# Eight-core hybrid decoder layer: near squares moved behind the key stage, earlier columns, reordered mixer steps, another warm-up

## The chip, the cores and the metric

The kernel runs on all 8 cores of one Trainium2 chip. The metric is the device time of the slowest core in microseconds (us); lower is better. Engines are named TensorE (PE in the rows, PEld for its weight loads), VectorE (DVE), ScalarE (ACT), GpSimd (POOL) and SyncE (SP, which issues most transfers).

## The reference

One decoder layer, batch 1, 1024 tokens, model width 1024, float32:

```
h = rmsnorm(x, norm1_g)
q, k, v, gate_b, gate_c, u = split(h @ w_in)      # 512 columns each, 8 heads of 64
attn = dilated sliding-window attention (three windows, ALiBi bias) of q, k, v
y = gate_b * causal_conv3(gate_c * u)
x = x + concat(group_rmsnorm(attn), group_rmsnorm(y)) @ w_out
h = rmsnorm(x, norm2_g)
up = causal_conv3(h @ ffn_up);  x = x + (silu(gate) * val) @ ffn_down
out = rmsnorm(x, final_norm_g)
```

The RMS norms need the sum of squares of each token over the 1024 channels; the kernel gets it as squares on ScalarE, sums over the channel tiles on VectorE, and a matmul with a matrix of 1/1024 on TensorE.

## The kernel before

Each core computes 128 tokens of the output. Channels lie on the partitions, in KT = 8 tiles of 128; the 512 attention channels make NJ = 4 tiles. The 256 *near* tokens (its own and those before them) get projected keys and values; all *far* tokens (772 columns of x, the tensors `xc`) are never projected: the queries are turned instead, by a product with the key weights, and multiplied with x itself.

The order on TensorE up to the context is written out by hand:

- *Warm-up*: `WARM_UP` = 12 float32 products of `mean_all` with itself (two matmul instructions each), whose result nobody reads.
- *Keys*: `keys_tile(k)` for eight tiles. Weights and x are split into a high and a low fp32r part, so each tile has twelve matmuls of 256 columns. ScalarE makes the high parts (`wk_hi`, `h_hi`, order by `X_WITH`), VectorE the low ones (`wk_lo`, `h_lo`). The near squares (`sq_near`) and their sums stand in the same loops; behind key tile `SS_AFTER` = 6 TensorE multiplies the split sum (`sum_hi`, `sum_lo`) into bank 4, and ScalarE makes `rstd`, the reciprocal roots.
- *Values*: `values_tile(k)` for eight tiles, six matmuls of 512 columns each, from `wv_hi` and `wv_lo`. VectorE's program there is: splits of tiles 0 to 3, wait for `rstd_ready`, eight `h_own` (the normalised own tokens), four `keys` scaled, splits of tiles 4 to 7. GpSimd copies `rstd` to four places as soon as it is ready.
- *Mixer*: the list of `mixer_steps`. ("p", what, j) is a projection tile (q, c, u or b) through the ring of banks 2 and 3; ("qt", n) a turned query, scaled out of PSUM by ScalarE and VectorE, half each; ("squares", k), ("sumfar",) and ("ssfar",) the far squares, their split sum and its matmuls; ("near", i) and ("far", n) the scores; logits, exp and soft the softmax of block n on VectorE, ScalarE, VectorE; ("tp", n) its transposes on TensorE; halo, halologits, softh and tph the same for the two tokens ahead; ("cst", j) the statistics of y. Every engine goes through this list in order and does what of each step is its own.

Then come the context, the output projection and the gated MLP. SyncE issues the loads in program order with waits between: x and key weights, value weights, the four query weights, `params`, then (the keys full) `w_turned`, two further weights, and (the roots ready) the five `xc` loads. The weights of a projection go to a ring of slots (`load_w`), which waits for the slot's last user.

Of the kernel before, what the change touches and what calls it, by code (L numbers as in the profile page):

```python
# [6 lines left out]
F32 = mybir.dt.float32  # L7
# [28 lines left out]
SPLIT_LAG = 1  # L36
WARM_UP = 12
WV_PARTS = 4
SS_AFTER = 6
X_WITH = ((0,), (1,), (2, 3), (4, 5), (6, 7), (), (), ())  # L40
X_LOADS = ((1, 2), (2, 4), (4, 8))
FIRST_SET, SECOND_SET = (0, 1, 6, 7), (2, 3, 4, 5)
# [16 lines left out]
def mixer_steps(NJ, KT):  # L59

    q = [("p", "q", j) for j in range(NJ)]
    c, u, b = ([("p", what, j) for j in range(NJ)] for what in "cub")
    squares = [("squares", k) for k in range(KT)]
    soft = lambda n: [("logits", n), ("exp", n), ("soft", n)]
    steps = q + [("qt", n) for n in range(2 * KT)]
    steps += [*squares[0:2], c[0], *squares[2:6], u[0], *squares[6:8], ("sumfar",)]
    steps += [("near", 0), ("far", 0), ("far", 1), ("near", 1), ("far", 2), ("ssfar",), ("far", 3),
              *soft(0), *soft(1), b[0], ("tp", 0), *soft(2), c[1], ("tp", 1), *soft(3), u[1], ("tp", 2),
              ("near", 2), ("far", 4), ("tp", 3), *soft(4), ("far", 5), b[1], *soft(5), ("tp", 4), ("cst", 0),
              ("near", 3), ("halo",), ("far", 6), ("halologits",), c[2], ("tp", 5), *soft(6), ("far", 7), u[2], *soft(7), ("tp", 6),  # L70
              b[2], ("softh",), c[3], ("tp", 7), ("tph",), ("cst", 1), u[3], b[3], ("cst", 2)]
    return steps


# [65 lines left out]
def build_program(nc, head_d, xn, xc, xk, wt, wv, wk, wa, wb, wd, params_d, gf, bias_d, halo_bias_d, out):  # L140
# [43 lines left out]
    with ctx:  # L184
# [96 lines left out]
        def x_near(k):  # L281
            return head[:, 0:NEAR] if k == 0 else x_rest[:, k - 1, :]
# [128 lines left out]
        @block.sync  # L411
        def _(sp):
            def load_x(n):
                tiles = slice(X_LOADS[n][0] - 1, X_LOADS[n][1] - 1)
                sp.dma_start(x_rest[:, tiles, :], xn[:, tiles, :]).then_inc(x_in[n], 16)

            def load_wk(k):
                sp.dma_start(wk_raw[:, k, :], wk[k]).then_inc(wk_in[k], 16)

            def load_wv(n):  # L420
                sp.dma_start(wv_raw[:, wv_tiles(n), :], wv[:, wv_tiles(n), :]).then_inc(wv_in[n], 16)

            def load_w(n):
                before = w_before[n]
                if before is not None:
                    sp.wait_ge(ring_full, number[w_tiles[before]] + 1)
                elif n == W_EARLY + n_mix - W_EARLY:
                    sp.wait_ge(score_full, BLOCKS)
                    sp.wait_ge(ring_full, number["halo",] + 1)
                elif n == n_mix + W_RING - W_EXTRA:  # L430
                    sp.wait_ge(ctx_full, len(units))
                use = w_tiles[n]
                tile = wa[w_place[use[1:]]] if use[0] == "p" else wb[n - n_mix]
                sp.dma_start(w_slot(n), tile).then_inc(w_in[w_slots[n]], 16)

            def load_xc(n):
                tiles = (slice(0, 2), slice(2, 4), slice(4, 5), slice(5, 6), slice(6, KT))[n]
                dst = (xc_a[:, 0:2, :], xc_a[:, 2:4, :], xc_b[:, :, :], xc_d[:, :, :], xc_c[:, :, :])[n]
                sp.dma_start(dst, xc[:, tiles, :]).then_inc(xc_in[n], 16)

            def load_wd(i):
                if i >= WD_RING:
                    sp.wait_ge(wd_made, i - WD_RING + 1)
                sp.dma_start(wd_raw[:, i % WD_RING, :], wd[i]).then_inc(wd_in[i % WD_RING], 16)

            sp.dma_start(head[:], head_d).then_inc(head_in, 16)
            load_x(0)
            load_wk(1)
            load_x(1)
            load_wk(2)  # L450
            load_wk(3)
            load_x(2)
            for k in range(4, KT):
                load_wk(k)
            for n in range(WV_PARTS):
                load_wv(n)
            for n in range(NJ):
                load_w(n)
            sp.dma_start(params[:], params_d).then_inc(params_in, 16)
            sp.wait_ge(k_full, NJ)  # L460
            sp.dma_start(w_turned[:], wt).then_inc(wt_in, 16)
            load_w(NJ)
            load_w(NJ + 1)
            sp.wait_ge(rstd_ready, 1)
            for n in range(5):
                load_xc(n)
            sp.wait_ge(qt_full, 2 * KT)
            sp.dma_start(bias[:], bias_d).then_inc(bias_in, 16)
            sp.wait_ge(cleared, FIRST_CLEARED + 1)
            sp.dma_start(halo_prob[0:HALO * LOT, :], halo_bias_d).then_inc(halo_in, 16)  # L470
            for n in range(NJ + 2, NJ + 7):
                load_w(n)
            sp.wait_ge(far_split, 1)
            for n in range(2):
                tiles = slice(n * (GROUPS - 1), (n + 1) * (GROUPS - 1))
                sp.dma_start(x_far[:, tiles, :], xk[:, tiles, :]).then_inc(x_far_in[n], 16)
                if n == 0:
                    load_w(NJ + 7)
            for n in range(NJ + 8, n_mix + W_RING):
                load_w(n)  # L480
            sp.wait_ge(pv_full, NJ)
            loaded = n_mix + W_RING
            for i in range(NI):
                load_wd(i)
                for n in range(loaded, min(W_RING + n_mix + 2 * (i + 1), len(w_tiles))):
                    load_w(n)
                    loaded = n + 1
                if i == 4:
                    sp.dma_start(gf_row[:], gf.partition_broadcast(P)).then_inc(gf_in, 16)
            sp.wait_ge(result_ready, 1)  # L490
            sp.dma_start(out[:, 0:DVE_OUT], result[:, 0:DVE_OUT]).then_inc(stored, 16)
            sp.wait_ge(stored, 32)
# [53 lines left out]
        def _(act):  # L546
# [30 lines left out]
            for k in range(KT):  # L577
# [6 lines left out]
                for x in X_WITH[k]:  # L584
                    act.wait_ge(*x_load(x))
                    act.activation(h_hi[:, x, :], x_near(x), ACT.Copy, scale=g1[:, x:x + 1]).then_inc(h_hi_made, 1)
                    if x >= 3:
                        act.wait_ge(ss_summed, x - 2)
                    act.activation(sq_near[:, 0 if x == 0 else 1 + x % 2, :], x_near(x), ACT.Square).then_inc(x_squared, 1)
                if k == len(X_WITH) - 3:  # L590
                    act.wait_ge(ss_summed, KT - 1)
                    act.activation(sum_hi, sq_near[:, 0, :], ACT.Copy).then_inc(ss_hi_made, 1)
            split_wv(0)
            split_wv(1)
            act.wait_ge(consts, ALL_CONSTS)
            act.wait_ge(ss_full, 1)
            rsqrt(rstd[:, 0:NEAR], banks[4][:, 0:NEAR], rstd_ready, eps[:, 0:1])
            for k in range(2, KT):
                split_wv(k)
            act.wait_ge(v_full, 1)  # L600
            act.activation(V[:, 0, :], banks[6][:, :], ACT.Copy).then_inc(v_by_act, 1)
# [140 lines left out]
        def _(dve):  # L742
# [19 lines left out]
            for k in range(KT):  # L762
# [9 lines left out]
                for x in X_WITH[k]:  # L772
                    dve.wait_ge(h_hi_made, x + 1)
                    dve.scalar_tensor_tensor(out=h_lo[:, x, :], in0=x_near(x), scalar=g1[:, x:x + 1],
                                             in1=h_hi[:, x, :].bitcast(F32), op0=ALU.mult, op1=ALU.subtract).then_inc(h_made, 1)
                    if x >= 1:
                        dve.wait_ge(x_squared, x + 1)
                        if x >= 2:
                            dve.wait_ge(ss_summed, x - 1)
                        dve.tensor_tensor(sq_near[:, 0, :], sq_near[:, 0, :], sq_near[:, 1 + x % 2, :], ALU.add).then_inc(ss_summed, 1)  # L780
                if k == len(X_WITH) - 3:
                    dve.wait_ge(ss_hi_made, 1)
                    dve.tensor_tensor(sum_lo, sq_near[:, 0, :], sum_hi.bitcast(F32), ALU.subtract).then_inc(ss_split, 1)
            split_wv(0)
            split_wv(1)
            split_wv(2)
            split_wv(3)
            dve.wait_ge(rstd_ready, 1)
            for k in range(KT):
# [208 lines left out]
        def _(pe):  # L998
# [6 lines left out]


            pe.wait_ge(consts, 1)
            for _ in range(WARM_UP):
                pe.matmul(banks[7][:, 0:P], mean_all[:, :], mean_all[:, :], start=True, stop=True)

            def keys_tile(k):
                n = k % WK_RING
# [22 lines left out]

            for k in range(KT):
                keys_tile(k)
                if k == SS_AFTER:
                    pe.wait_ge(ss_split, 1)
                    pe.wait_ge(consts, ALL_CONSTS)  # L1040
                    pe.matmul(banks[4][:, 0:NEAR], mean_parts[:, :], sum_hi, start=True, stop=False)
                    pe.matmul(banks[4][:, 0:NEAR], mean_parts[:, :], sum_lo, start=False, stop=True).then_inc(ss_full, 1)
            for k in range(KT):
                values_tile(k)

            def free_ring(use):
                bank, before = banks_of[use]
# [344 lines left out]
```

## Time and profile before

| | us |
|---|---|
| median of 3 runs (lowest to highest) | 273.93 (273.76 to 274.04) |
| profiled execution, its own time | 273.93 |
| its span on the slowest core (core 7) | 271.8 |
| spans of the eight cores | 269.4 to 271.8 |
| TensorE busy in it | 257.7 (95%) |
| VectorE / ScalarE / GpSimd busy | 163.9 / 107.4 / 12.3 |

The span runs from the first to the last instruction of a core; the time of an execution holds a little more. Busy times of engines overlap. TensorE's matmuls are pipelined, so a row's duration is longer than the step from one matmul to the next. The granted clock is TensorE's: 1.00 is 2.4 GHz, 0.50 is 1.2 GHz.

### The profile page before, as it was taken

What the parts mean: (1) busy time and instruction counts of PE and PEld (TensorE: products, weight loads), DVE (VectorE), ACT (ScalarE), POOL (GpSimd) and SP (SyncE); (2) the same over time, 40 slices, a digit from 0 to 9 for tenths busy, and PEclk for the clock granted to TensorE, in tenths of its full rate; (3) what the DMA queues carried; (4) which work ended last, traced back from release to release, by engine and by line L of the source; (5) the groups of instructions that cost most, each with busy time, mean ns of one, the idle gap of its engine ahead of it and who ended that gap; (6) DMA issues with size and microseconds to landing.
All of it is one profiled execution on the core that took longest, in us unless ns stands there. A gap on an engine that the chain in (4) does not pass through costs nothing.

```text
span 271.8 us, 5510 instructions; the slowest of 8 cores (269.4 to 271.8 us)
## 1 busy us (share of the span) xinstructions
PE 257.7 (95%) x2184; PEld 239.2 (88%) x2184; DVE 163.9 (60%) x438; ACT 107.4 (39%) x247; POOL 12.3 (5%) x45
## 2 busy tenths in 40 slices
PE   8799899997899979999999999999999999999992
PEld 8688699886798979889889999999999999999981
DVE  2697428764746352335233269997777777777772
ACT  3785008853443242333423343343324224223263
POOL 6004031001000000000000000000000000000000
PEclk9999999999999997999999999999999999999998
DMA  7999999599993099994413995999999999933001
GB/s 141 282 296 345 320 322 308 154 243 327 336 318 139 0 230 311 338 339 177 157 45 120 256 304 216 252 222 324 333 337 338 339 322 299 320 119 123 0 0 77
DMA packets 17240, 64.05 MB, mean 236 GB/s; under 512 B 1920, under 2 KB 2496, under 8 KB 16704
## 3 DMA queue, kind: packets, MB, share of 16 engines
q1 hardware_dynamic: 16928, 63.25, 74.3%
q10 hardware_dynamic: 288, 0.46, 0.5%
q8 instruction: 17, 0.28, 0.4%
q14 instruction: 7, 0.06, 0.1%
HBM read 63.18 MB, written 0.52 MB: 234 GB/s over the span
## 4 chain that ended last, share of the span: by engine, by line
PE 75%; DVE 11%; ACT 7%; DMA 3%; issue 3%; SPq 1%; DVEq 0%; ACTq 0%
PE bank L1074 40%; PE bank L1215 8%; PE bank L1002 4%; PE bank L1004 4%; PE bank L1003 4%; PE bank L1150 3%; DMA wk_raw<-in_wk 3%; ACT q_turned L621 3%; PE bank L1235 3%; DVE sq_far L888 2%; PE bank L1189 1%; DVE h_own L790 1%; ACT sq_far L631 1%; PE bank L1230 1%; DVE sq_near L780 1%
## 5 line engine op out<-in xcount | busy, mean ns | idle before, releaser
L1074 PEld LDWEIGHTS bank<-h_norm,w_late 128*128 128x128 f32 x384 | 45.0, 190 | 1.0
L1074 PE MATMUL bank<-h_norm,w_late 128*128 128x130 f32 x384 | 45.2, 274 | 0.0
L1074 PE MATMUL bank<-h_own,w_first 128*128 128x130 f32 (+1 forms) x224 | 28.1, 284 | 0.3 <-DVE y L869 0.3
L1074 PEld LDWEIGHTS bank<-h_own,w_first 128*128 128x128 f32 x224 | 27.3, 199 | 0.8 <-DVE y L869 0.6
L608 ACT ACTIVATE act_z<-z_g 128x128 f32<-128x128 f32 x22 | 6.8, 309 | 49.4 <-DVE z_g L819 49.4
L759 DVE TENSOR_TENSOR wd_lo<-wd_raw,wd_hi 128x1024 fp32r<-128x1024 f32 x21 | 25.6, 1218 | 0.0
L572 ACT ACTIVATE wd_hi<-wd_raw 128x1024 fp32r<-128x1024 f32 x22 | 22.9, 1042 | 0.0
L1074 PE MATMUL bank<-h_norm,w_first 128*128 128x130 f32 x192 | 22.5, 274 | 0.0
L1074 PEld LDWEIGHTS bank<-h_norm,w_first 128*128 128x128 f32 x192 | 22.2, 190 | 0.3
L1215 PE MATMUL bank<-far_T,x_far 64*128 64x256 f32 (+2 forms) x192 | 21.5, 382 | 0.0
L1215 PEld LDWEIGHTS bank<-far_T,x_far 64*128 64x128 f32 x192 | 19.2, 186 | 2.0
L1002 PE MATMUL bank<-wd_hi,a_hi 128*128 128x512 f32 x44 | 18.8, 427 | 0.0
L1004 PE MATMUL bank<-wd_hi,a_lo 128*128 128x512 f32 x44 | 17.3, 394 | 0.0
L1003 PE MATMUL bank<-wd_lo,a_hi 128*128 128x512 f32 x44 | 17.3, 393 | 0.0
L1074 PE MATMUL bank<-mix,w_late 128*128 128x130 f32 x128 | 15.2, 276 | 0.6 <-DVE mix L960 0.6
L1074 PEld LDWEIGHTS bank<-mix,w_late 128*128 128x128 f32 x128 | 14.6, 190 | 0.9 <-DVE mix L960 0.9
L819 DVE SCALAR_TENSOR_TENSOR z_g<-bank,params,z_g 128x128 f32<-128x128 f32 x40 | 14.0, 351 | 1.4
L819 DVE SCALAR_TENSOR_TENSOR z_v<-bank,params,z_v 128x128 f32<-128x128 f32 x40 | 14.0, 351 | 1.4
L613 ACT ACTIVATE a_hi<-a_full 128x128 fp32r<-128x128 f32 x22 | 6.8, 310 | 18.4 <-DVE a_full L830 18.4
L943 DVE TENSOR_SCALAR context<-bank,head 128x256 f32<-128x256 f32 x16 | 7.3, 480 | 11.0 <-PE bank L1215 11.0
L679 ACT ACTIVATE context<-bank,head 128x256 f32<-128x256 f32 x16 | 7.2, 475 | 12.8 <-PE bank L1215 12.8
L816 DVE TENSOR_SCALAR z_g<-bank,params 128x128 f32<-128x128 f32 x20 | 7.0, 349 | 8.0 <-PE bank L1074 7.9
(203 smaller groups left out, 433.6 us busy)
## 6 DMA issues: line engine op xcount, KB each, us to landing
w_late<-in_wb SPq DMA_DIRECT2D x35, 512.0 KB, 12.7
wd_raw<-in_wd SPq DMA_DIRECT2D x22, 512.0 KB, 12.7
w_first<-in_wa SPq DMA_DIRECT2D x14, 512.0 KB, 14.5
w_first<-in_wb SPq DMA_DIRECT2D x13, 512.0 KB, 14.2
x_far<-in_xk SPq DMA_DIRECT2D x2, 1536.0 KB, 13.6
wv_raw<-in_wv SPq DMA_DIRECT2D x4, 512.0 KB, 12.6
w_turned<-in_wt SPq DMA_DIRECT2D x1, 2048.0 KB, 14.2
w_extra<-in_wb SPq DMA_DIRECT2D x4, 512.0 KB, 10.5
```

What stands on the lines that cost most here:

```text
L572: act.activation(wd_hi[:, i % WD_RING], wd_raw[:, i % WD_RING], ACT.Copy).then_inc(wd_hi_made, 1)
L621: act.activation(q_turned[:, k, :, 4 * jj:4 * jj + 4:2, :].rearrange("p b h i -> p h b i"), banks[QT_EVEN[n % QT_DEEP]][:, 0:2 * QW].rearr ...
L759: dve.tensor_tensor(wd_lo[:, n], wd_raw[:, n], wd_hi[:, n].bitcast(F32), ALU.subtract).then_inc(wd_made, 1)
L819: ins = dve.scalar_tensor_tensor(out=zw, in0=p[:, tap:tap + P], scalar=ffn_w[:, tap, tile:tile + 1], in1=zw, op0=ALU.mult, op1=ALU.add)
L943: ins = dve.tensor_scalar(context[:, k, :, g * LOT:(g + 1) * LOT].rearrange("p h (b i) -> p b h i", b=2), p[:, 0:LANES].rearrange("p (b h ...
L1002: pe.matmul(p, l_hi, r_hi, start=first, stop=False)
L1003: pe.matmul(p, l_hi, r_lo, start=False, stop=False)
L1004: return pe.matmul(p, l_lo, r_hi, start=False, stop=last)
L1074: ins = pe.matmul(p, tile[:, k, :], rhs(k), start=first and k == ks[0], stop=last and k == ks[-1])
L1150: ins = pe.matmul(banks[SCORE_BANKS[n % 4]][:, far_columns(n)], q_turned[:, k, n].rearrange("p h i -> p (h i)"), x_cols(k, far_start(n), W ...
L1215: ins = pe.matmul(p[:, 0:width], x_far[rows, tile, k * P:(k + 1) * P], far_T[rows, c, g, 0:width], start=r == 0, stop=r == 2)
L1235: ins = pe.matmul(p[own(h), 0:TALL], wv_raw[:, k, h * HD:(h + 1) * HD], context[:, k, h, :], start=False, stop=k == KT - 1)
```

## The change

The near squares, their sums and the split of the sum leave the key loops and stand behind the first split of the value weights, with further splits between them (`SPLITS_WITH`); the mean matmuls follow value tile 2 instead of key tile 6. The first two `xc` loads go ahead of `w_turned`, the others ahead of the weights of c0, u0 and b0, and b0's load is issued with those. In the mixer list the first four far squares stand between the query projections, c0 and u0 go behind the first scores, and the later steps are in another order. Half of the warm-up becomes eight fp32r matmuls, six of them of 64 rows and 256 columns.

```diff
-SS_AFTER = 6
+SS_AFTER = 2
+SPLITS_WITH = (3, 7)
...
-    steps = q + [("qt", n) for n in range(2 * KT)]
-    steps += [*squares[0:2], c[0], *squares[2:6], u[0], *squares[6:8], ("sumfar",)]
-    steps += [("near", 0), ("far", 0), ("far", 1), ("near", 1), ("far", 2), ("ssfar",), ("far", 3),
-              *soft(0), *soft(1), b[0], ("tp", 0), *soft(2), c[1], ("tp", 1), *soft(3), u[1], ("tp", 2),
-              ("near", 2), ("far", 4), ("tp", 3), *soft(4), ("far", 5), b[1], *soft(5), ("tp", 4), ("cst", 0),
-              ("near", 3), ("halo",), ("far", 6), ("halologits",), c[2], ("tp", 5), *soft(6), ("far", 7), u[2], *soft(7), ("tp", 6),
-              b[2], ("softh",), c[3], ("tp", 7), ("tph",), ("cst", 1), u[3], b[3], ("cst", 2)]
+    steps = [s for j in range(NJ) for s in (q[j], squares[j])] + [("qt", n) for n in range(2 * KT)]
+    steps += [*squares[4:8], ("sumfar",)]
+    steps += [("near", 0), ("far", 0), ("far", 1), ("near", 1), ("far", 2), ("ssfar",), ("far", 3), c[0], *soft(0), u[0], *soft(1),
+              b[0], ("tp", 0), *soft(2), c[1], ("tp", 1), *soft(3), ("near", 2), ("far", 4), ("tp", 2),
+              ("far", 5), *soft(4), u[1], ("tp", 3), ("near", 3), ("halo",), ("halologits",), *soft(5), b[1], ("tp", 4),
+              ("far", 6), *soft(6), ("softh",), c[2], ("cst", 0), ("tp", 5), ("far", 7), *soft(7), u[2], ("tp", 6), ("tph",),
+              b[2], ("tp", 7), c[3], ("cst", 1), u[3], b[3], ("cst", 2)]
...
             sp.dma_start(params[:], params_d).then_inc(params_in, 16)
+            load_xc(0)
+            load_xc(1)
             sp.wait_ge(k_full, NJ)
             sp.dma_start(w_turned[:], wt).then_inc(wt_in, 16)
-            load_w(NJ)
-            load_w(NJ + 1)
+            load_xc(2)
             sp.wait_ge(rstd_ready, 1)
-            for n in range(5):
-                load_xc(n)
+            load_xc(3)
+            load_xc(4)
+            for n in range(NJ, NJ + 3):
+                load_w(n)
             sp.wait_ge(qt_full, 2 * KT)
...
-            for n in range(NJ + 2, NJ + 7):
+            for n in range(NJ + 3, NJ + 7):
                 load_w(n)
...
-                    if x >= 3:
-                        act.wait_ge(ss_summed, x - 2)
-                    act.activation(sq_near[:, 0 if x == 0 else 1 + x % 2, :], x_near(x), ACT.Square).then_inc(x_squared, 1)
-                if k == len(X_WITH) - 3:
-                    act.wait_ge(ss_summed, KT - 1)
-                    act.activation(sum_hi, sq_near[:, 0, :], ACT.Copy).then_inc(ss_hi_made, 1)
             split_wv(0)
-            split_wv(1)
+            for x in range(KT):
+                if x >= 3:
+                    act.wait_ge(ss_summed, x - 2)
+                act.activation(sq_near[:, 0 if x == 0 else 1 + x % 2, :], x_near(x), ACT.Square).then_inc(x_squared, 1)
+                if x in SPLITS_WITH:
+                    split_wv(SPLITS_WITH.index(x) + 1)
+            act.wait_ge(ss_summed, KT - 1)
+            act.activation(sum_hi, sq_near[:, 0, :], ACT.Copy).then_inc(ss_hi_made, 1)
+            split_wv(3)
             act.wait_ge(consts, ALL_CONSTS)
             act.wait_ge(ss_full, 1)
             rsqrt(rstd[:, 0:NEAR], banks[4][:, 0:NEAR], rstd_ready, eps[:, 0:1])
-            for k in range(2, KT):
+            for k in range(4, KT):
                 split_wv(k)
...
-                    if x >= 1:
-                        dve.wait_ge(x_squared, x + 1)
-                        if x >= 2:
-                            dve.wait_ge(ss_summed, x - 1)
-                        dve.tensor_tensor(sq_near[:, 0, :], sq_near[:, 0, :], sq_near[:, 1 + x % 2, :], ALU.add).then_inc(ss_summed, 1)
-                if k == len(X_WITH) - 3:
-                    dve.wait_ge(ss_hi_made, 1)
-                    dve.tensor_tensor(sum_lo, sq_near[:, 0, :], sum_hi.bitcast(F32), ALU.subtract).then_inc(ss_split, 1)
             split_wv(0)
-            split_wv(1)
-            split_wv(2)
+            for x in range(1, KT):
+                dve.wait_ge(x_squared, x + 1)
+                if x >= 2:
+                    dve.wait_ge(ss_summed, x - 1)
+                dve.tensor_tensor(sq_near[:, 0, :], sq_near[:, 0, :], sq_near[:, 1 + x % 2, :], ALU.add).then_inc(ss_summed, 1)
+                if x in SPLITS_WITH:
+                    split_wv(SPLITS_WITH.index(x) + 1)
+            dve.wait_ge(ss_hi_made, 1)
+            dve.tensor_tensor(sum_lo, sq_near[:, 0, :], sum_hi.bitcast(F32), ALU.subtract).then_inc(ss_split, 1)
             split_wv(3)
             dve.wait_ge(rstd_ready, 1)
             for k in range(KT):
...
-            for _ in range(WARM_UP):
+            for _ in range(WARM_UP // 2):
                 pe.matmul(banks[7][:, 0:P], mean_all[:, :], mean_all[:, :], start=True, stop=True)
+            pe.wait_ge(consts, 5)
+            for _ in range(2):
+                pe.matmul(banks[7][:, 0:P], mean_parts[:, :], mean_parts[:, :], start=True, stop=True)
+            twice = mean_parts[:, None, :].broadcast_to((P, 2, P))
+            for _ in range(3):
+                for rows, bank in ((slice(0, HD), banks[6]), (slice(HD, P), banks[7])):
+                    pe.matmul(bank[:, 0:2 * P].rearrange("p (a i) -> p a i", a=2), mean_parts[rows, :], twice[rows], start=True, stop=True)
...
             for k in range(KT):
                 keys_tile(k)
+            for k in range(KT):
+                values_tile(k)
                 if k == SS_AFTER:
                     pe.wait_ge(ss_split, 1)
...
-            for k in range(KT):
-                values_tile(k)
```

## Rows read from the trace of the kernel before

**Rows 1.** The page: its first line, and GB/s in 40 equal slices of 6.8 us.
```profile
span 271.8 us, 5510 instructions; the slowest of 8 cores (269.4 to 271.8 us)
...
GB/s 141 282 296 345 320 322 308 154 243 327 336 318 139 0 230 311 338 339 177 157 45 120 256 304 216 252 222 324 333 337 338 339 322 299 320 119 123 0 0 77
```

**Rows 2.** Timeline of TensorE, keys and values: start, us, line, operation, [idle before, releaser].
```profile
11.20 0.74 PE L1016 MATMUL bank<-h_hi,wk_hi 128*128 128x256 f32 x4 [1.40 <-ACT h_hi L586]
...
20.22 0.28 PE L1041 MATMUL bank<-sums_near,mean_parts 128*128 128x256 f32 x1
...
21.90 0.40 PE L1002 MATMUL bank<-wv_hi,h_hi 128*128 128x512 f32 x1
...
28.23 0.50 PE L1002 MATMUL bank<-wv_hi,h_hi 128*128 128x512 f32 x1 [0.70 <-DVE wv_lo L754]
...
33.83 7.31 PE L1074 MATMUL bank<-h_own,w_first 128*128 128x130 f32 x64
```

**Rows 3.** TensorE's waits, 0 to 125 us: us in total, times, longest.
```profile
PE bank L1189 <- DVE prob L927: 1.9, 2, 1.2
...
PE bank L1171 <- DVE halo_prob L934: 1.5, 1, 1.5
...
PE bank L1129 <- DVE sums_far L891: 0.6, 1, 0.6
...
PE bank L1074 <- DVE y L869: 0.3, 1, 0.3
```

**Rows 4.** Window 102 to 106 us, core 2, then 7: busy (instructions), granted clock.
```profile
102.00:106.00 4.00, 4.00 (x37) 3.85 (x37) 1.18 (x4) 0.94 (x3) 0.00 (x0) 1.00 1.01 303
...
102.00:106.00 4.00, 4.00 (x23) 4.00 (x23) 0.35 (x1) 0.99 (x5) 0.00 (x0) 0.58 0.98 311
```

**Rows 5.** Timeline of ScalarE: three rows of core 7, one of core 1.
```profile
15.62 0.40 ACT L589 ACTIVATE sq_near<-x_rest 128x256 f32<-128x256 f32 x1
...
18.47 1.14 ACT L566 ACTIVATE wv_hi<-wv_raw 128x512 fp32r<-128x512 f32 x2
...
20.72 0.48 ACT L560 ACTIVATE rstd<-bank,eps 128x256 f32<-128x256 f32 x1 [1.12 <-PE bank L1042]
...
18.53 1.15 ACT L566 ACTIVATE wv_hi<-wv_raw 128x512 fp32r<-128x512 f32 x2 [0.73 <-DMA wv_raw<-in_wv]
```

**Rows 6.** Timeline of VectorE, 19 to 30 us.
```profile
19.28 1.29 DVE L754 TENSOR_TENSOR wv_lo<-wv_raw,wv_hi 128x512 fp32r<-128x512 f32 x2
...
23.62 0.48 DVE L790 SCALAR_TENSOR_TENSOR h_own<-head,rstd 128x132 f32<-128x132 f32 x1
...
24.84 1.41 DVE L790 SCALAR_TENSOR_TENSOR h_own<-x_rest,head,rstd 128x132 f32<-128x132 f32 x5
...
26.18 1.41 DVE L795 TENSOR_TENSOR keys<-bank,rstd 128x256 f32<-128x256 f32 x4
27.50 2.48 DVE L754 TENSOR_TENSOR wv_lo<-wv_raw,wv_hi 128x512 fp32r<-128x512 f32 x4
```

**Rows 7.** Timeline of GpSimd.
```profile
21.80 2.62 POOL L527 COPY rstd<-rstd 128x256 f32<-128x256 f32 x4 [15.97 <-ACT rstd L562]
```

**Rows 8.** DMA issues: count, KB each, us from issue to landing.
```profile
w_turned<-in_wt SPq DMA_DIRECT2D x1, 2048.0 KB, 14.2
```

**Rows 9.** Timeline of VectorE in the mixer, 41 to 68 us.
```profile
41.88 7.87 DVE L879 TENSOR_SCALAR q_turned<-bank,head 128x288 f32<-128x288 f32 x16 [0.34 <-PE bank L1122]
51.23 0.96 DVE L888 TENSOR_TENSOR sq_far<-sq_far 128x772 f32<-128x772 f32 x1 [1.48 <-ACT sq_far L631]
...
64.91 0.32 DVE L899 TENSOR_TENSOR bank<-bank,rstd 128x144 f32<-128x144 f32 x1 [3.12 <-ACT rstd L643]
...
67.57 0.31 DVE L899 TENSOR_TENSOR bank<-bank,rstd 128x144 f32<-128x144 f32 x1
```

**Rows 10.** Timeline of TensorE in the mixer, up to the first context matmuls.
```profile
49.11 3.87 PE L1074 MATMUL bank<-h_own,w_first 128*128 128x132 f32 x32
...
107.95 17.37 PE L1215 MATMUL bank<-far_T,x_far 64*128 64x256 f32 x155
```

## The prediction

> **What bounds the kernel now.** I read the page's first line and the spans of the cores, then TensorE's timeline with its waits, and last the timelines of ScalarE, VectorE and GpSimd beside each gap. The slowest core spans 271.8 us [rows 1]; the profiled execution took 273.93 us, 2.1 us more than its span, and that is also the median of the runs shown. TensorE is the bound nearly everywhere, so what counts is only when it must wait, or runs at the lower of its two clocks.
>
> Three stretches matter. *Keys*: tile 2 starts at 11.20 after a wait, the two mean matmuls come at 20.22, the last tile behind them, and the values at 21.90 [rows 2]. Fourteen matmuls of 256 columns in 1.68 us make 0.12 each, 1.44 for a tile of twelve. From 11.20, six tiles would end at 19.84, so ScalarE and VectorE, who split the operands, cost about 1.8 us in between, beside 0.24 us for the mean matmuls. *Values*: eight tiles of six matmuls, 0.228 us each, thus 1.37 us; only the fifth waits, 0.70 us, and the queries start at 33.83 [rows 2]. *Mixer*: TensorE's long waits there are for probabilities (1.9 in two), for the halo's (1.5), for the far sums (0.6) and for y (0.3) [rows 3]. After the halo's wait the granted clock is 0.58 in the stretch 102 to 106 us on core 7, 1.00 on core 2, that is 23 matmuls against 37 [rows 4].
>
> **The warm-up and the key stage.** Twelve instructions of the old warm-up stay, eight cheap ones replace the other twelve. The first key tile may start about a microsecond sooner, but tile 1 and tile 2 wait for loads as they do now, so nothing passes 11.20. Even if the clock came up a tile later, the cover is the slack found below (1.5 us at tile 2 of the values), and what goes beyond that would be paid. Without squares (0.40 us by the row, of which 0.31 until the next can start [rows 5]) and sums (0.33 on VectorE, by the keys of the same size, four in 1.32 [rows 6]) the splits run ahead of TensorE, and the values can begin at 11.20 + 6 × 1.44 + some 0.25 for one late load = 20.1, 1.8 us sooner.
>
> **The values stage, where this is lost.** The squares can't start sooner than the first value weights: their split on ScalarE stands ahead, and core 1 waits for their landing until 18.53 [rows 5]; core 7 starts that split at 18.47 [rows 5]. From there, with 0.52 per split on ScalarE, 0.61 on VectorE [rows 6], and about 0.03 between engines:
> - ScalarE: squares 0 to 2 by 20.0; square 3 waits for a sum (20.16), then the second split; VectorE's second split ends at 21.80. TensorE wants it at 21.45.
> - Squares 4 to 7 and sums 4 to 7 go hand in hand, each pair waiting for the other; the last sum ends at 23.50, the third split at 24.27, where TensorE, who wanted it at 23.2, loses another microsecond. This is the slack of 1.5 us named above: 24.31 against 20.08 + 2 × 1.37.
> - Tile 2 ends at 25.78 and the mean matmuls at 26.02. From these matmuls the reciprocal roots take what they take now: ScalarE starts 0.5 us after the first matmul [rows 2, 5] and needs 0.93, so they are there at 27.2. Now comes what was hidden. VectorE's program still has h_own and the keys ahead of the split of tile 4, and TensorE has only tile 3 left (until 27.4). In the trace the eight h_own take 23.62 to 26.18, the keys 1.32, the split 0.68 [rows 6]: 4.56 us, so tile 4 can start at 31.85.
> - GpSimd copies the roots four times, 21.80 to 24.42 [rows 7]. The first three h_own beside it took 0.41 us each (23.62 to 24.84), the last five 0.27 [rows 6]. In the new order all the copies run beside h_own: some seven at 0.41 add 0.6 us. Bounds: 0 and, if VectorE had to let the copies pass whole, 2.6. I take 0.6, as the rows are of these same instructions.
>
> So tile 4 starts at 32.45 instead of 28.23: **+4.2 us**, with a wait of 5.0 us instead of 0.70. The Trainium skill (SBUF — State Buffer, Who interferes with whom) says that VectorE with two inputs in SBUF and a GpSimd instruction that reads SBUF exclude each other for a whole instruction. By it the four copies would be paid in full, 2.6 us instead of 0.6; the 0.41 against 0.27 us shows a smaller price, which is why it is a rival only.
>
> **The clock behind this wait.** Shorter waits were punished already: after the 1.5 us ahead of the halo's transposes, the clock on core 7 stood at 0.58 of full speed for 4 us, which lost 0.42 × 4 = 1.7 us; on core 2 it stayed at 1.00 in that step [rows 3, 4]. Behind 5 us I expect the lower level on most cores. Bounds 0 and 3.4 (twice that loss); I take **+1.7 us**, the row's price, since the slowest core sets the time.
>
> **The loads.** xc 0 and 1, 1.58 MB, now go ahead of the turned weights. These were issued as the keys ended, at 21.9 [rows 2], and landed 14.2 us later [rows 8], about 36.2; at the 308 to 322 GB/s of slices 5 to 7 [rows 1] the 1.58 MB take 5.0 us, so they land near 41.2. The first turned query, 7.24 us behind the first projection, wants them at 33.83 + 7.24 + 5.9 = 47. The other xc columns come sooner than now, and c0, u0, b0 behind them (3.2 MB in all, some 10 us) land near 51.5, ten microseconds ahead of use. Cost nothing; if the values stage did not slip, the turned weights would be wanted at 41.1 and be 0.1 us late.
>
> **The mixer**, in the old trace's time (queries at 33.83; the delay above is added later). Half of the far squares and sums now run between the query projections, where ScalarE and VectorE idle. One addition (0.96 us [rows 9]) falls just behind the last projection, so VectorE's sixteen turned queries start at 42.3 instead of 41.88; they take 7.87 us [rows 9], and near 0, which needs all of them, starts at 50.25. TensorE was done with them at 49.11 and had c0 and u0 to do [rows 10]: **+1.14 us**.
>
> Then TensorE's own work follows in another order. Its waits from there to the context at 107.95 [rows 10] were 0.6 + 1.9 + 0.3 + 1.5 = 4.3 us [rows 3]; each begins at the end of a matmul, 0.15 us after the next one would have been issued, which gives 0.75 for five of them, and small gaps below the list are some 0.4: 5.45 in all, and 1.7 of clock. Are they covered? Far sums: four squares fewer behind the turned queries, done by 56.8; TensorE asks at 58.4, behind near and far 0 to 2. Softmaxes: VectorE starts one each 2.66 us (64.91 to 67.57 [rows 9]); the first may start behind c0 at 63.4, its probabilities are there at 66.1, and TensorE, with u0 and b0 to do, wants them at 66.65. The second at 68.9 for 68.9, the third 72.5 for 72.45: no reserve, so I charge 0.1. From then on TensorE has the far keys and the halo between, and the reserve grows to 3 us. The halo's probabilities are there at 90.0, asked at 92.65; so this wait and its clock loss go. Sum: −5.45 − 1.7 + 1.14 + 0.1 = **−5.9 us**, and −6.1 if each gap is replayed singly; I take −6.0.
>
> Beyond the context nothing changes but the start: the weights of the output come after far 7, some 11 us ahead of the context instead of 15, and there is still a long DMA pause in between.
>
> **Sum.** 273.93 + 4.2 + 1.7 − 6.0 = 273.8 us. About 0.2% (0.55 us) is what a measurement of this kernel can tell from no change, so the forecast is: no change to be seen, a large loss and a large gain in balance.
>
> **Rivals.**
> - *The clock is spared*: the 5 us wait leaves it up, or the fall is over during the wait. For it: core 2 went through the same step unharmed [rows 4]; against: core 7 did not, and the wait is three times as long. 272.1. Chance 0.24.
> - *The wait at tile 4 is shorter*: the splits of the later tiles get ahead of h_own, or the roots come sooner, by half of the 4.2. Only the order in VectorE's program speaks, and it speaks against. 271.7 with the clock lost. Chance 0.10.
> - *The softmax chain stays the bound* (slower): VectorE has no reserve at the first three probabilities, and each step late there is late for all that follow; from 0.5 us late at the second on, TensorE waits at each of the next ones, some 2 us. 275.8. Chance 0.20.
> - *GpSimd's copies block h_own whole*: 2.0 us more, 275.8. Chance 0.11. It is the result of the skill's rule, SBUF — State Buffer, Who interferes with whom.
> - *The forecast*, 273.1 to 274.5: 0.35, with 0.05 of it on either side of the 0.2%.
>
> Faster: 0.24 + 0.10, less 0.04 of the first that ends within 0.2%, plus 0.05: 0.35. Same: 0.25 + 0.04, rounded to 0.30. Slower: 0.20 + 0.11 + 0.05, rounded to 0.35. The range 272.0 to 275.9 reaches into both sides and leaves out the second rival and the ends of the others.
>
> **What would show it.** In the new trace: tile 2 of the keys again near 11.2, the values about 1.8 us sooner; waits of some 0.4 and 1 us at tiles 1 and 2 of the values, then one of about 5 us at tile 4 with h_own and keys beside it; a granted clock near 0.5 behind it for some 3.4 us; a wait of 0.7 us ahead of near 0; no wait for probabilities over 0.2 us and none for the halo; the context some 6 us sooner, counted from the first query projection. It is wrong if the wait at tile 4 is under 3 us, if the clock stays at 1.00 behind it, or if the waits for probabilities remain.

## The result, and the profile after

275.89 us median (275.77 to 276.12, 4 runs) against 273.99 for the kernel before (273.76 to 274.14, 4 runs): a ratio of 1.0071, 95% interval 1.0054 to 1.0089. The change costs 1.9 us, where 273.8 us, no change to be seen, was forecast; the time lies inside the range given, on its slow side. Executions in which a die of the chip ran at a lower clock throughout, or which took over 1.5% longer than the fastest of the same kernel, are left out of all ratios and medians here; since e1_mixer has no others to compare, it was repeated as e10_mixer_again.

The slowest core is now core 6, 273.7 us against 271.8 on core 7 [rows 1]. First the page of the changed kernel, its span and the granted clock in 40 slices (of 6.8 us), where slices 5 and 6 are new:

```profile
span 273.7 us, 5502 instructions; the slowest of 8 cores (270.5 to 273.7 us)
...
PEclk9999779999999999999999999999999999999997
```

TensorE's waits in the whole span (us in total, times, longest one), answering to [rows 3]. The waits for probabilities, the halo, the far sums and y are gone, and a long one for wv_lo has come, with two smaller ones ahead of it:

```profile
PE bank L1007 <- DVE wv_lo L760: 6.0, 3, 4.7
PE bank L1028 <- ACT h_hi L590: 2.9, 2, 2.0
PE bank L1014 <- POOL mean_all L508: 1.0, 1, 1.0
PE bank L1155 <- DVE q_turned L884: 0.8, 1, 0.8
```

TensorE's timeline, answering to [rows 2, 10] (start, us, line, operation, idle before and its releaser):

```profile
11.26 0.74 PE L1028 MATMUL bank<-h_hi,wk_hi 128*128 128x256 f32 x4 [1.96 <-ACT h_hi L590]
...
20.33 0.50 PE L1007 MATMUL bank<-wv_hi,h_hi 128*128 128x512 f32 x1
...
22.38 0.50 PE L1007 MATMUL bank<-wv_hi,h_hi 128*128 128x512 f32 x1 [0.39 <-DVE wv_lo L760]
...
24.94 0.50 PE L1007 MATMUL bank<-wv_hi,h_hi 128*128 128x512 f32 x1 [0.90 <-DVE wv_lo L760]
...
26.44 0.28 PE L1055 MATMUL bank<-sums_near,mean_parts 128*128 128x256 f32 x1
...
32.89 0.79 PE L1007 MATMUL bank<-wv_hi,h_hi 128*128 128x512 f32 x1 [4.69 <-DVE wv_lo L760]
...
40.94 7.31 PE L1086 MATMUL bank<-h_own,w_first 128*128 128x130 f32 x64
...
57.53 1.07 PE L1155 MATMUL bank<-keys,q_pairs 128*32 128x256 f32 x16 [0.79 <-DVE q_turned L884]
...
109.63 5.67 PE L1227 MATMUL bank<-far_T,x_far 64*128 64x256 f32 x50
```

The keys end 1.6 us sooner than before (20.33 against 21.90), and tile 4 of the values starts 4.66 us later (32.89 against 28.23). From there to the queries it takes 8.05 us instead of 5.60. From the queries to the context it takes 68.69 us instead of 74.12, so 5.43 are won. Sum: 4.66 + 2.45 − 5.43 = +1.68 at the context, and 0.2 more behind it, which was not followed further: 1.9. (Of the 74.12, some 1.65 us are the fall of the clock in the mixer: on cores 2 and 4 of the kernel before, where it did not fall, the same way takes 72.46 and 72.45.)

VectorE beside the long wait, answering to [rows 6], and ScalarE's first split, answering to [rows 5]. The wait is this list: h_own for 2.94 us, the keys for 1.33, then the split, whose first product TensorE takes up 0.73 us later:

```profile
27.89 0.35 DVE L795 SCALAR_TENSOR_TENSOR h_own<-head,rstd 128x132 f32<-128x132 f32 x1 [1.94 <-ACT rstd L566]
28.16 2.75 DVE L795 SCALAR_TENSOR_TENSOR h_own<-x_rest,head,rstd 128x132 f32<-128x132 f32 x7
30.83 1.40 DVE L800 TENSOR_TENSOR keys<-bank,rstd 128x256 f32<-128x256 f32 x4
32.16 2.48 DVE L760 TENSOR_TENSOR wv_lo<-wv_raw,wv_hi 128x512 fp32r<-128x512 f32 x4
```

```profile
18.92 0.63 ACT L570 ACTIVATE wv_hi<-wv_raw 128x512 fp32r<-128x512 f32 x1 [2.01 <-DMA wv_raw<-in_wv]
```

TensorE in short windows around the end of this wait (busy time and instructions, granted clock, DMA): the clock falls while TensorE waits and comes back at about 38 us, five microseconds of work later. It fell on all eight cores, on core 2 only once tile 4 had started there (at 33.09; 1.00 up to 33 us, 0.70 on average in the next one). Answers to [rows 4], which showed one fall of 4 us in the mixer; that one is gone (1.00 from 95 to 110 us on every core).

```profile
28.00:30.00 2.00, 0.20 (x1) 1.00 1.02 311
30.00:32.00 2.00, 0.00 (x0) 0.84 1.04 363
32.00:33.00 1.00, 0.11 (x1) 0.50 0.95 281
...
37.00:38.00 1.00, 1.00 (x4) 0.50 1.02 307
38.00:39.00 1.00, 1.00 (x5) 0.90 0.74 237
39.00:40.00 1.00, 1.00 (x6) 1.00 0.90 263
```

### The profile page after: what moved, and what is told of

Read it like the earlier page. It is cut to its first block, busy times and chain, and to the rows that moved or that the text cites. A ratio compares the mean times of both kernels' runs of the same rounds, so it can differ in the third digit from the quotient of the medians.

```text
span 273.7 us, 5502 instructions; the slowest of 8 cores (270.5 to 273.7 us)
## 1 busy us (share of the span) xinstructions
PE 256.6 (94%) x2180; PEld 237.3 (87%) x2180; DVE 164.3 (60%) x438; ACT 107.8 (39%) x247; POOL 13.2 (5%) x45
## 4 chain that ended last, share of the span: by engine, by line
PE 80%; DVE 8%; DMA 4%; ACT 3%; SPq 2%; issue 1%; DVEq 0%; ACTq 0%
PE bank L1086 42%; PE bank L1227 8%; PE bank L1162 6%; PE bank L1007 5%; PE bank L1009 5%; PE bank L1008 5%; DMA wv_raw<-in_wv 4%; PE bank L1247 3%; DVE q_turned L884 2%; SPq L419 2%; PE bank L1155 1%; PE bank L1201 1%; DVE h_own L795 1%; PE bank L1242 1%; DVE sq_near L787 1%
## 5 line engine op out<-in xcount | busy, mean ns | idle before, releaser
L1086 PE MATMUL bank<-h_own,w_first 128*128 128x130 f32 (+1 forms) x224 | 27.0, 277 | 0.2 <-DVE c_sb L863 0.2
L1086 PEld LDWEIGHTS bank<-h_own,w_first 128*128 128x128 f32 x224 | 25.9, 190 | 0.8 <-DVE c_sb L863 0.4
L1086 PEld LDWEIGHTS bank<-h_norm,w_first 128*128 128x128 f32 x192 | 22.2, 190 | 0.3
L1007 PE MATMUL bank<-wv_hi,h_hi 128*128 128x512 f32 x16 | 7.7, 483 | 6.0 <-DVE wv_lo L760 6.0
## 6 DMA issues: line engine op xcount, KB each, us to landing
w_turned<-in_wt SPq DMA_DIRECT2D x1, 2048.0 KB, 21.8
```

The source lines that it names most:

```text
L1007: pe.matmul(p, l_hi, r_hi, start=first, stop=False)
L1086: ins = pe.matmul(p, tile[:, k, :], rhs(k), start=first and k == ks[0], stop=last and k == ks[-1])
```

## The experiments

All kernels were compared with the kernel before on the same chip. The theory: the loss is the order of VectorE's program behind the later roots, and the clock behind the wait that this makes; the mixer list is a gain by itself.

### One part at a time

**e1_mixer and e10_mixer_again**: the kernel before, with the new `mixer_steps` and the new order of loads only.

```diff
-    steps = q + [("qt", n) for n in range(2 * KT)]
+    steps = [s for j in range(NJ) for s in (q[j], squares[j])] + [("qt", n) for n in range(2 * KT)]
...
+            load_xc(0)
+            load_xc(1)
             sp.wait_ge(k_full, NJ)
```

> The kernel before with the new mixer list and the new order of loads, and nothing else of the change. Order theory (the loss is the wait at value tile 4 and the clock behind it, the mixer list alone is a gain): the profile of the changed kernel has 68.7 us from the first query projection to the context against 74.1 before, so 5.4 us less, and the queries start where they did before; the turned weights, which land near 42 there, are wanted at 41.1, which takes about 1 us back: 269 to 270 us. Rival (the list only looks good because the late queries gave loads and softmaxes time): at most 2.5 us less, 271.5 us or more, with new waits for xc, turned weights or probabilities.

> The same kernel as e1_mixer, once more, since all of that one's times had a disturbed die. Order theory: 274.0 - 5.4 + about 1.2 for the late turned weights = 269.8, 268.8 to 270.5. Rival (the list needs the late queries): 271.5 or more.

e1_mixer: 294.2 to 294.9 us, so no ratio; in its profiled execution six of the eight cores span 266.1 to 267.0 us. e10_mixer_again: a ratio of 0.9903 (0.9859 to 0.9947), that is about 271.3 us. Faster, as the theory said, but by 2.7 us and not by 4, and the rival's bound of 271.5 is inside the interval. The trace, of an execution of 274.48 us where the seven behind the ratio took 269.12 to 272.78, tells what is missing. Core 0 of it, TensorE's timeline:

```profile
33.58 7.31 PE L1077 MATMUL bank<-h_own,w_first 128*128 128x130 f32 x64
41.05 8.33 PE L1125 MATMUL bank<-queries,w_turned 64*128 64x144 f32 x128 [0.17 <-issue]
50.17 1.07 PE L1146 MATMUL bank<-keys,q_pairs 128*32 128x256 f32 x16 [0.79 <-DVE q_turned L882]
...
102.28 8.04 PE L1218 MATMUL bank<-far_T,x_far 64*128 64x256 f32 x72
```

and, of the slowest core, core 2, the wait ahead of the turned queries and the load of their weights (the last number is the time from issue to landing):

```profile
PE bank L1125 <- issue: 3.4, 1, 3.4
```

```profile
w_turned<-in_wt SPq DMA_DIRECT2D x1, 2048.0 KB, 22.3
```

Where the turned weights are in time, the list gives 68.70 us from the queries to the context, the 68.69 of the changed kernel: the 5.4 us don't need late queries. The order of the loads takes some of it back: the wait is 0 to 3.4 us, by core. The profile puts it down to "issue", since no instruction releases it; it is for the load, which on core 2 was issued at 22.2 and landed at 44.5, and the turned queries start at 44.60. On that core the granted clock is 0.50 behind the wait, from 44 to 50 us, which costs another 2.5 us: near 0 starts 22.43 us behind the queries instead of 16.59. Six of the seven executions behind the ratio have one or two cores at 269.5 to 270.7 us and the others near 266.5; the seventh has none above 267.0 and took 269.12, which is what the theory said. The list and the order of the loads were changed together; what each does alone was not run.

**e2_squares**: the kernel before with the near squares behind the key stage only.

```diff
-                    act.activation(sq_near[:, 0 if x == 0 else 1 + x % 2, :], x_near(x), ACT.Square).then_inc(x_squared, 1)
...
+            for x in range(KT):
+                if x >= 3:
+                    act.wait_ge(ss_summed, x - 2)
+                act.activation(sq_near[:, 0 if x == 0 else 1 + x % 2, :], x_near(x), ACT.Square).then_inc(x_squared, 1)
```

(ScalarE's part; VectorE's sums, the splits and the mean matmuls move as in the change.)

> The kernel before with the near squares moved behind the key stage, and nothing else. Order theory: the wait at value tile 4 of about 4.7 us and the low clock behind it come alone, and the halo's wait in the mixer stays: 274.0 + 4.7 + 2.4 = 281 us, 280 to 282. Rival (the loss comes from the loads or the new list, the squares are neutral because the keys end 1.6 us sooner): 273 to 276 us.

281.2 and 281.5 us, against 273.9 to 274.5: 7.2 us lost, where the theory had 7.1. The wait comes alone, with the mixer's old waits behind it; on the slowest core, core 2:

```profile
32.65 0.80 PE L1004 MATMUL bank<-wv_hi,h_hi 128*128 128x512 f32 x1 [4.67 <-DVE wv_lo L757]
39.79 7.31 PE L1076 MATMUL bank<-h_own,w_first 128*128 128x130 f32 x64
...
107.14 0.96 PE L1173 MATMUL bank<-ident,halo_prob 128*128 128x16 f32 x6 [1.54 <-DVE halo_prob L936]
```

That the sum fits so well on this core is partly luck. Tile 4 starts 4.4 us later than on the slowest core before, but the clock behind the wait costs only 1.5 (7.14 us from tile 4 to the queries against 5.60); 1.6 more are lost behind the halo's wait, where the clock stays low longer than before (75.76 us from the queries to the context against 74.12). On core 1 the two terms come as the theory has them, 4.5 and 2.5, and the mixer takes what it took.

**e3_warmup**: the kernel before with the new warm-up only.

```diff
-            for _ in range(WARM_UP):
+            for _ in range(WARM_UP // 2):
...
+            for _ in range(2):
+                pe.matmul(banks[7][:, 0:P], mean_parts[:, :], mean_parts[:, :], start=True, stop=True)
```

> The kernel before with the new warm-up alone. Order theory: hidden behind the loads of key tiles 1 and 2: within 0.5 us of 274.0. Rival (the shorter warm-up lets the clock come up late or fall in the key stage): 274.8 us or more, with a granted clock below 1.00 before 15 us.

Ratio 0.9992 (0.9972 to 1.0013): no change to be seen, as costed.

### The terms of the loss, one by one

**e4_splits_first**: the changed kernel, the splits of tiles 4 to 7 ahead of the roots.

```diff
             split_wv(3)
+            for k in range(4, KT):
+                split_wv(k)
             dve.wait_ge(rstd_ready, 1)
...
-            for k in range(4, KT):
-                split_wv(k)
```

(the same on ScalarE, ahead of its wait for `ss_full`)

> The changed kernel with the splits of value tiles 4 to 7 ahead of the wait for the reciprocal roots on ScalarE and VectorE (they were behind the roots, h_own and the keys). Nothing is left out. Order theory: the wait of 4.7 us and the low clock (2.4 us) go, the queries start near 33.5: 275.9 - 7.1 = 268.8 us, up to 270.4 if the turned weights are then 1.6 us late. Rival (the wait only moves: h_own is now late for the queries, or the loss lies elsewhere): 273 us or more, with a wait of TensorE for h_own.

Ratio 0.9928 (0.9903 to 0.9952), 272.0 us: 3.9 us below the changed kernel, not 5.5 to 7.1. The wait at tile 4 is gone and the queries start at 31.56 on the slowest core (31.32 to 33.18 by core); but then TensorE waits for the turned weights, and the clock falls behind this wait instead:

```profile
31.56 7.31 PE L1086 MATMUL bank<-h_own,w_first 128*128 128x130 f32 x64
41.85 11.00 PE L1134 MATMUL bank<-queries,w_turned 64*128 64x144 f32 x128 [2.99 <-issue]
```

```profile
39.00:42.00 3.00, 0.15 (x2) 0.83 0.89 306
42.00:44.00 2.00, 2.00 (x18) 0.50 1.00 364
```

The sixteen turned queries take 11.00 us instead of 8.1. The expectation had this load 1.6 us late and no clock loss behind it.

**e5_fill**: the changed kernel, TensorE kept busy in its wait.

```diff
             for k in range(KT):
+                if k == 4:
+                    for _ in range(18):
+                        pe.matmul(banks[5][:, :], mean_parts[:, :], wv_hi[:, 0, :], start=True, stop=True)
                 values_tile(k)
```

> The changed kernel with 18 products nobody reads (512 columns, into the free bank 5) on TensorE ahead of value tile 4, that is in its wait. It computes the same and more. Clock theory: the wait at tile 4 shrinks from 4.7 to about 0.5 us without tile 4 starting sooner, the granted clock stays at 1.00 behind it, and the 2.4 us that the low clock cost on the slowest core come back: 273.5 us, 273.0 to 274.2. Rival (the clock is no cost of its own, the loss is the start of tile 4 alone): 275.6 to 276.2.

Ratio 0.9990 (0.9980 to 1.0000), 273.9 us: 2 us of the changed kernel's 275.9 come back, by eighteen products that nobody reads. On the slowest core tile 4 starts no sooner (33.05), the clock stays up, and the queries follow 5.58 us later instead of 8.05:

```profile
28.21 4.24 PE L1053 MATMUL bank<-wv_hi,mean_parts 128*128 128x512 f32 x18
33.05 0.50 PE L1007 MATMUL bank<-wv_hi,h_hi 128*128 128x512 f32 x1 [0.60 <-DVE wv_lo L760]
...
38.63 6.64 PE L1089 MATMUL bank<-h_own,w_first 128*128 128x130 f32 x58
```

```profile
33.00:36.00 3.00, 2.94 (x13) 1.00 1.01 299
```

**e6_pool_late**: the changed kernel, GpSimd's copies behind h_own.

```diff
-            pool.wait_ge(rstd_ready, 1)
+            pool.wait_ge(h_own_ready, 1)
             for n in range(1, GROUPS + 1):
```

> The changed kernel with GpSimd's copies of the reciprocal roots held back until h_own is made. Contention theory: the eight h_own take 2.94 us beside the copies and 8 x 0.27 = 2.15 without, so tile 4 starts 0.8 us sooner: 275.1 us, 274.8 to 275.4 (the clock may hide some of it). Rival (the copies cost h_own nothing): 275.9. Second rival (they exclude each other whole): 273.9 or less.

Ratio 1.0018 (0.9996 to 1.0040), median 274.65: about 1.2 us below the changed kernel; the two intervals don't touch. VectorE on its slowest core: the eight h_own take 2.14 us, 28.20 to 30.34:

```profile
28.20 0.35 DVE L795 SCALAR_TENSOR_TENSOR h_own<-head,rstd 128x132 f32<-128x132 f32 x1 [1.94 <-ACT rstd L566]
28.47 1.95 DVE L795 SCALAR_TENSOR_TENSOR h_own<-x_rest,head,rstd 128x132 f32<-128x132 f32 x7
30.34 1.41 DVE L800 TENSOR_TENSOR keys<-bank,rstd 128x256 f32<-128x256 f32 x4
```

So the copies cost h_own 0.80 us in all. The forecast counted from the kernel before, where three of the eight stood beside a copy already: there they took 2.56 us, so the new order adds 0.38, where 0.6 was forecast. In e6_pool_late the wait at tile 4 is 3.95 us on all eight cores, 0.73 less than on the changed kernel's; that the rest of the 1.2 us comes from the copies is not shown, as the way from tile 4 to the queries took 6.96 to 8.44 us by core.

### A version that beats both

**e7_loads**: e4_splits_first with one xc load less ahead of the turned weights, and two far squares less between the projections.

```diff
-    steps = [s for j in range(NJ) for s in (q[j], squares[j])] + [("qt", n) for n in range(2 * KT)]
-    steps += [*squares[4:8], ("sumfar",)]
+    steps = [q[0], squares[0], q[1], squares[1], q[2], q[3]] + [("qt", n) for n in range(2 * KT)]
+    steps += [*squares[2:8], ("sumfar",)]
...
             load_xc(0)
-            load_xc(1)
             sp.wait_ge(k_full, NJ)
             sp.dma_start(w_turned[:], wt).then_inc(wt_in, 16)
+            load_xc(1)
             load_xc(2)
```

> e4_splits_first with one xc load ahead of the turned weights instead of two, and only the first two far squares between the query projections. Load theory: the turned weights land 2.5 us sooner, the wait ahead of the first turned query (3.0 us on the slowest core there) and the low clock behind it go; the far squares, now six behind the turned queries, reach TensorE 0 to 1 us late: 271.9 - 3.0 - 1.7 = 267.2, 266 to 268 us. Rival (the far squares become the wait, or xc comes too late for the scores): 270 us or more.

Ratio 0.9807 (0.9772 to 0.9842), 268.63 us; 3.4 us below e4_splits_first, 0.6 above the upper end of the range expected. The wait for the turned weights is 0.72 us on the slowest core instead of 2.99, the far sums are 0.40 us late:

```profile
41.11 8.11 PE L1134 MATMUL bank<-queries,w_turned 64*128 64x144 f32 x128 [0.72 <-issue]
50.01 1.07 PE L1155 MATMUL bank<-keys,q_pairs 128*32 128x256 f32 x16 [0.79 <-DVE q_turned L884]
```

**e8_c_first**: e7_loads with c0 ahead of near 0.

```diff
-    steps += [("near", 0), ("far", 0), ("far", 1), ("near", 1), ("far", 2), ("ssfar",), ("far", 3), c[0], *soft(0), u[0], *soft(1),
+    steps += [c[0], ("near", 0), ("far", 0), ("far", 1), ("near", 1), ("far", 2), ("ssfar",), ("far", 3), *soft(0), u[0], *soft(1),
```

> e7_loads with the projection c0 back between the turned queries and near 0. Cover theory: c0 (1.8 us) covers the 0.8 us in which TensorE waits for the last turned query, and nothing else moves: 0.6 to 1.0 us less than e7_loads. Rival (c0 only pushes the first softmax back): equal to e7_loads or slower.

Ratio 0.9770 (0.9753 to 0.9787), 267.68 us: about 1.0 below e7_loads, 6.3 below the kernel before. On its slowest core no wait over 0.3 us is left in the mixer; on five others TensorE waits 0.6 to 1.4 us for the weights of c0, and these are the cores that started their queries soonest.

**e9_near_in_keys**: e8_c_first with the near squares back in the key stage.

```diff
-SS_AFTER = 2
-SPLITS_WITH = (3, 7)
+SS_AFTER = 6
```

(and the loops of the near squares and the splits as in the kernel before)

> e8_c_first with the near squares, their sums and the splits of the value weights where they were in the kernel before (key stage, mean matmuls behind key tile 6). Landing theory: the near squares' move gains nothing even when the splits go first, since the value stage there waits for the value weights and for the chain of squares (0.9 us at tile 2), while the old order waits 0.7 us at tile 4: within 0.6 us of e8_c_first, 267.2 to 268.4. Rival (the keys' 1.6 us reach the end once the splits are first): 269.2 us or more.

Ratio 0.9755 (0.9722 to 0.9788), 267.79 us: equal to e8_c_first. The move of the near squares, which gave the change its name, is worth nothing that can be seen even where it does no harm: in e8_c_first the queries start at 31.21 to 33.89 us by core, in e9_near_in_keys at 33.15 to 33.90, so that the slowest core starts them at the same time. (The two kernels differ by the move and by the splits going first, both at once.)

## Why the prediction was wrong

The wait at tile 4, the fall of the clock behind it and the gain of the mixer list came as forecast in kind; what failed is their sizes, above all that of the clock's term: 2.45 us where 1.7 was taken. Three terms were mis-sized, all in the same direction (start of tile 4 by 0.46, clock by 0.75, mixer by 0.57 us), in a sum of large terms of both signs that left −0.1; 0.2 us more lie behind the context. One sentence on the loads, which does not enter the sum, was far off for other kernels than this one.

- *Keys, values 0 to 3*: close to what was worked out. The values begin 1.6 us sooner (1.8 forecast), tiles 1 and 2 wait 0.39 and 0.90 (0.4 and 1.0).
- *Start of tile 4*: +4.66 instead of +4.2. From the first split of the value weights it takes 13.97 us on core 6, and 13.98 in the forecast (18.47 to 32.45); that split started at 18.92 and not at 18.47, since ScalarE waited 2.01 us for the landing of these weights. On every core of this trace the split waits for its load and starts between 16.29 (core 7) and 19.12 (core 2), and tile 4 starts 13.96 to 13.99 us behind it. So the forecast took one core's landing for that of the core that would be slowest; here this was core 6, with a late landing and a high price of the clock, while core 2 landed still later and lost less to the clock. Inside the chain h_own took 0.2 less than forecast (2.94 us against 2.56 + 0.6), and the roots came about as much later: the first h_own starts 8.97 us behind the first split, where 8.7 was forecast. (The prediction's 27.2 + 4.56 makes 31.76, where it goes on with 31.85.)
- *The clock behind the wait*: the term that was most off, 2.45 instead of 1.7. The price was taken from the fall in the mixer, 0.42 of 4 us, as if every fall were equally long. This one lasted through five microseconds of work. By core the way from tile 4 to the queries took 7.08 us (core 3) to 8.07 (core 4), against 5.60 at full clock: 1.5 to 2.5 us for waits of equal length (4.67 to 4.69), and the slowest core had one of the highest. The bound of 3.4 covered it; e5_fill shows it as a cost of its own.
- *The mixer*: −5.43 instead of −6.0. Near 0 starts 16.59 us behind the queries, forecast 16.42. From there to the context 52.10 us, forecast 51.7: beside the listed waits there are gaps of 0.1 to 0.2 us (one of 0.17 for c_sb is listed; a block of far scores takes 2.14 us from 77.81 to 79.95, and 1.96 from 80.41 to 82.37) that the replay had as zero. They were not added up one by one.
- *The loads*: hidden in the changed kernel, as forecast, but only by the values stage's delay. The sentence that they would otherwise be 0.1 us late was wrong: the turned weights landed at 42.3 (issued 20.49, 21.8 us) and not at 41.2, and without the delay the wait is 0 to 3.4 us (e10_mixer_again), 3.0 on the slowest core of e4_splits_first, with a low clock behind it in both.
- *The warm-up*: nothing, as forecast (e3_warmup).
- *The rivals*: the clock was not spared, the wait was not shorter, the softmax chain did not stay the bound. That GpSimd's copies block h_own whole did not happen: h_own lost 0.80 us, against the 1.88 for which the copies run in the changed kernel. The rule of the Trainium skill (SBUF — State Buffer, Who interferes with whom) that they contend agrees with the rows; its full exclusion does not.

The rule of the Trainium skill (TensorE: Matmul & The Clock Gate, Why this matters for your kernels) that long idle gaps between bursts of matmuls send TensorE back to the lower clock agrees with this trace: 0.50 behind a wait of 4.69 us, 1.00 when the same wait is filled.

## What to carry to other kernels

When a result is made later, read on in the program of the engine that uses it: what stands ahead of the next thing TensorE needs becomes the wait, and here four splits moved up by a few lines undo it. A gain in a stage reaches the end only if the next one doesn't wait for something else, here for value weights whose first split starts between 16.3 and 19.1 us by core: the cores with the late ones keep nothing of a shorter key stage. A forecast that is a small difference of large terms should be given the width of these terms, and each of them looked at on all cores, as another may be the slowest then. A long wait of TensorE was paid twice here, and the filler got the second part back at no cost that can be seen.

## What the runs showed of the hardware

- The loss of clock behind a wait of the same length (4.67 to 4.69 us) differs by core from 1.5 to 2.5 us in the changed kernel, and from 1.4 to 2.9 in e2_squares (7.01 to 8.46 us against 5.60). The slowest core paid 2.45 in the one and 1.5 in the other.
- Products that nobody reads, issued into such a wait, keep the granted clock at 1.00 and were worth 2 us of 276.
- With GpSimd's four copies beside them for the first 2.0 us, eight h_own took 2.94 us, alone 2.14. Taken in turn, the eight and four copies of 0.40 us (as most of them took beside the keys in e6_pool_late) would need 3.7 us: contention, but far from serial.
- In e6_pool_late the copies run beside the keys and the splits instead. The four keys, with one operand in PSUM, take 1.41 us, as they do without copies (1.40); the four splits, with both operands in SBUF, take 2.86 instead of 2.48.
